# Second branch projection of a two-block transformer by products of 512 and 256 columns with sums on VectorE, and other PSUM banks for the gates and both branches

## The edit

1. `brb` uses `features` through `wide`, as `bra` does: for each feature tile and each of four output tiles, one matmul of 512 columns and one of 256 instead of three of 256. Each group fills four whole banks.
2. DVE adds the halves of each `brb` bank into `tmp` with `sum_out` (16 more reductions in all) and multiplies the sigmoids with `tmp` instead of PSUM.
3. The banks of `bra`, `brb` and `out2` go in one alternation: 0-3 for even groups, 4-7 for odd ones. The last gate group (g = 15) moves to banks 4-5.
4. The waits ahead of each group follow the new banks.

```diff
-               ("gates", 2 * KT), ("bra", 16), ("out2", 16), ...
+               ("gates", 2 * KT), ("bra", 16), ("brb", 16), ("out2", 16), ...
+def gate_bank(g):
+    return 2 * (g % 2) if g < KT - 1 else 4
@@ DVE, gate_sums
-                    sum_out(2 * (g % 2) + m, gates[:, 2 * g + m, :])
+                    sum_out(gate_bank(g) + m, gates[:, 2 * g + m, :])
@@ DVE, first branch
-                    sum_out(4 - 4 * (g % 2) + m, tmp[:, m, :])
+                    sum_out(4 * (g % 2) + m, tmp[:, m, :])
@@ DVE, second branch
                 e.wait_ge(weights_used, b + 4)
+                e.wait_ge(gated, KT + 4 * g)
+                for m in range(4):
+                    sum_out(4 * (g % 2) + m, tmp[:, m, :])
                 e.wait_ge(gate_open, 4 + g + 1)
                 for m in range(2):
                     v = gates[:, KT + 4 * g + 2 * m:KT + 4 * g + 2 * m + 2, :]
-                    e.tensor_tensor(v, v, by_two(ps[:, 4 + 2 * (g % 2) + m, :]), ALU.mult).then_inc(gated, 2)
+                    e.wait_ge(sums_ready, SUMS["brb"] + 4 * g + 2 * m + 2)
+                    e.tensor_tensor(v, v, tmp[:, 2 * m:2 * m + 2, :], ALU.mult).then_inc(gated, 2)
@@ PE, gate_chunks
-                    if ch % 4 == 0 and g >= 2:
+                    if ch % 4 == 0 and g == KT - 1:
+                        e.wait_ge(sw_flipc, PAIRS)
+                    elif ch % 4 == 0 and g >= 2:
                         e.wait_ge(sums_ready, SUMS["gates"] + 2 * (g - 1))
@@ PE, first branch
-                if g == 1:
-                    e.wait_ge(sums_ready, SUMS["gates"] + 2 * KT)
-                elif g >= 2:
+                if g < 2:
+                    e.wait_ge(sums_ready, SUMS["gates"] + 2 * (KT - 1 + g))
+                else:
                     e.wait_ge(sums_ready, SUMS["bra"] + 4 * (g - 1))
-                b = 4 - 4 * (g % 2)
+                b = 4 * (g % 2)
@@ PE, second branch
-                if g == 0:
-                    e.wait_ge(sums_ready, SUMS["bra"] + 12)
-                elif g >= 2:
-                    e.wait_ge(gated, KT + 4 * (g - 1))
-
-                def brb_jobs(kt, whi, wlo, first_, last, g=g):
-                    if g == 0:
-                        e.wait_ge(o2_lo, 4 + kt // 2 + 1)
-                    for m in range(4):
-                        r = three(e, half(4 + 2 * (g % 2) + m // 2, m % 2), whi[:, tok(m)], wlo[:, tok(m)],
-                                  pair[:, 8 + kt, 0], pair[:, 8 + kt, 1], first_ and m % 2 == 0, last)
-                    return r
-                group(e, BASE["brb"] + 4 * g, 4, 2, GW, brb_jobs)
-            e.wait_ge(sums_ready, SUMS["bra"] + 16)
+                e.wait_ge(sums_ready, SUMS["brb"] - 4 + 4 * g)
+                b = 4 * (g % 2)
+                group(e, BASE["brb"] + 4 * g, 4, 2, GW, wide(range(b, b + 4), lambda kt: pair[:, 8 + kt]),
+                      need=None if g else lambda kt: e.wait_ge(o2_lo, 4 + kt // 2 + 1))
@@ PE, output projection
-                if g == 1:
-                    e.wait_ge(gated, 2 * KT)
-                if g:
-                    e.wait_ge(sums_ready, SUMS["out2"] - 4 + 4 * g)
+                e.wait_ge(sums_ready, SUMS["out2"] - 4 + 4 * g)
```

More of the change, by code:

```diff
@@ L138 @@
 for _s, _n in (("out", 12), ("up", 88), ("down", 16), ("qa", 8), ("kva", 2), ("qkb", 16),
-               ("gates", 2 * KT), ("bra", 16), ("out2", 16), ("up2", 88), ("down2", 16)):
+               ("gates", 2 * KT), ("bra", 16), ("brb", 16), ("out2", 16), ("up2", 88), ("down2", 16)):
     SUMS[_s] = N_SUMS
@@ L2231, in gate_chunks @@
                         for m in range(2):
-                            last = features(e, 2 * (g % 2) + m, split_view(hi, c, 4, T)[:, k, tok(m)],
+                            last = features(e, gate_bank(g) + m, split_view(hi, c, 4, T)[:, k, tok(m)],
                                             split_view(lo, c, 4, T)[:, k, tok(m)], px(kt), kt == 0, kt == KT - 1)
```

## What the kernel has to compute

```
ya = sliding_window_attention(qa, ka, va, sinks) @ w_branch_a      # 1024 -> 2048
yb = stick_breaking_attention(qb, kb, vb) @ w_branch_b             # 1024 -> 2048
merged = sigmoid(ga) * ya + sigmoid(gb) * yb
x = x + merged @ w_out
x = x + swiglu(rmsnorm(x) , w_ffn_in, w_ffn_down)
```

## Baseline

| | |
|---|---|
| median of 3 runs | 2608.34 us (2608.03 to 2609.39) |
| the profiled execution, its own time | 2608.45 us |
| span from first to last instruction | 2606.7 us |
| PE busy | 2581.4 us (99%) |
| PE weight loads busy | 2215.0 us (85%) |
| DVE busy | 1763.4 us (68%) |
| ACT busy | 1217.2 us (47%) |
| mean granted TensorE clock | 0.999 of full speed |

### One profiled run, no edit

The page is one execution under the profiler, slowest core; times in us unless marked ns, Lnnn a source line. Parts: engine busy times, 40 slices in busy tenths (PEclk is TensorE's granted clock), DMA queues, the critical chain, the costliest instruction groups (busy, mean ns, idle before and its releaser), DMA issues.

```text
span 2606.7 us, 36354 instructions
## 1 busy us (share of the span) xinstructions
PE 2581.4 (99%) x14864; PEld 2215.0 (85%) x14864; DVE 1763.4 (68%) x2433; ACT 1217.2 (47%) x1602; POOL 33.3 (1%) x30
## 2 busy tenths in 40 slices
PE   8999999999999999999999999999999999999998
PEld 5788778888888888888888888899888888888887
DVE  3377977888888877555666677676766666665444
ACT  4442444455555555444433555545544444444443
POOL 2100000000000000000000000000000000000000
PEclk9999999999999999999999999999999999999999
DMA  9887975667777655555555544465555555555654
GB/s 393 349 311 267 333 245 175 228 222 236 239 237 234 212 192 180 194 193 193 184 190 187 169 138 137 162 191 190 186 192 187 188 192 190 190 187 199 195 193 140
DMA packets 151414, 548.72 MB, mean 211 GB/s; under 512 B 16976, under 2 KB 18896, under 8 KB 150352
## 3 DMA queue, kind: packets, MB, share of 16 engines
q1 hardware_dynamic: 148464, 540.34, 61.3%
q10 hardware_dynamic: 2784, 6.06, 0.8%
HBM read 543.72 MB, written 2.10 MB: 209 GB/s over the span
## 4 chain that ended last, share of the span: by engine, by line
PE 94%; DVE 3%; DMA 1%; ACT 1%; issue 0%; ACTq 0%; SPq 0%; DVEq 0%
PE ps L485 41%; PE ps L484 21%; PE ps L497 5%; PE ps L496 5%; PE ps L495 5%; PE ps L489 3%; PE ps L482 3%; PE ps L490 3%; PE ps L491 3%; PE ps L483 1%; PE ps L1781 1%; DVE lo L437 1%; DVE raw L448 1%; PE ps L2003 1%; PE ps L1972 1%; DMA raw_deep<-in_stream 0%
## 5 line engine op out<-in xcount | busy, mean ns | idle before, releaser
L437 DVE TENSOR_TENSOR lo<-raw,hi 128x1024 fp32r<-128x1024 f32 x815 | 992.6, 1223 | 718.0 <-ACT hi L424 715.9
L485 PE MATMUL ps<-pair,hi 128*128 128x512 f32 x3994 | 1390.7, 392 | 0.0
L424 ACT ACTIVATE hi<-raw 128x1024 fp32r<-128x1024 f32 x815 | 860.5, 1059 | 1057.4 <-PE ps L485 766.7
L484 PE MATMUL ps<-pair,lo 128*128 128x256 f32 x3994 | 1119.4, 280 | 0.1
L485 PEld LDWEIGHTS ps<-pair,hi 128*128 128x128 f32 x3994 | 749.9, 188 | 161.2
L484 PEld LDWEIGHTS ps<-pair,lo 128*128 128x128 f32 x3994 | 749.9, 188 | 6.4 <-issue 2.8
L485 PE MATMUL ps<-hid,hi 128*128 128x512 f32 x688 | 238.7, 392 | 0.0
L484 PE MATMUL ps<-hid,lo 128*128 128x256 f32 x688 | 192.3, 280 | 0.0
L1328 DVE TENSOR_REDUCE tmp<-ps 128x256 f32<-128x512 f32 x244 | 165.4, 683 | 0.4
L485 PEld LDWEIGHTS ps<-hid,hi 128*128 128x128 f32 x688 | 129.2, 188 | 28.4
L448 DVE CUSTOM_DVE_ANT_0 raw<-raw,c_bc 128x1024 f32<-128x1024 f32 x128 | 152.8, 1218 | 0.0
(11 more groups left out here) (358 smaller groups left out, 2580.9 us busy)
## 6 DMA issues: line engine op xcount, KB each, us to landing
raw<-in_stream SPq DMA_DIRECT2D x983, 512.0 KB, 4.2
raw_deep<-in_stream SPq DMA_DIRECT2D x31, 512.0 KB, 10.9
xc<-in_xc SPq DMA_DIRECT2D x4, 1024.0 KB, 7.9
x<-in_x ACTq DMA_DIRECT2D x1, 2048.0 KB, 9.0
c_bc<-in_c_bc SPq DMA_DIRECT2D x1, 1024.0 KB, 10.5
bias<-in_rpb ACTq DMA_DIRECT2D x4, 256.0 KB, 4.8
g_bc<-in_g_bc ACTq DMA_DIRECT2D x1, 1024.0 KB, 4.8
out<-out_sb SPq DMA_DIRECT2D x4, 256.0 KB, 2.7
```

What stands on the lines that cost most here:

```text
L424: e.activation(hi[:, c % R, :], raw_of(p), ACT.Copy).then_inc(hi_ready, 1)
L437: e.tensor_tensor(lo[:, c % R, :], raw_of(p), hi[:, c % R, :].bitcast(F32), ALU.subtract)\
L484: e.matmul(out[:, T:2 * T], wlo, act[:, 0, :], start=False, stop=False)
L485: return e.matmul(out, whi, both_, start=False, stop=last)
```

## On the chip

Change in run time: +0.13%.

The changed kernel takes 2612.0 us (median of 22 runs, 2610.55 to 2614.75) against 2609.06 us for the kernel before (22 runs, 2607.51 to 2610.93) in the same sessions. The medians lie 2.9 us (0.11%) apart; the ratio on record is 1.0013 with a 95% interval of 1.0008 to 1.0019, so the change is slower by 0.08 to 0.19%. The forecast was 3.15 us, 0.12%, and 2611.6 us in all; the 0.4 us between this and 2612.0 is smaller than the drift of the kernel before, whose median was 2608.34 us when the forecast was made. The profiled execution took 2611.45 us with a span of 2609.6 us, 2.9 more than before.

A forecast was written before the change was run, and what follows sets the result against it. PE, busy 99%, was taken as the bound, with the DVE and ACT round setting the second branch's pace after the change: stalls 3.81 less gain 0.66 is +3.15 us, 2608.45 + 3.15 = 2611.6 us, range 2607.6 to 2613.2.

The forecast's parts named there:

- The gain on PE: Second branch: each of four groups shortens from 11.27 to 11.10 us with 64 matmuls instead of 96, 0.66 us in all.
- Four sums: Second branch on DVE: four `sum_out` a group add 2.40 us, as in the first branch.
- The multiply costs the same from SBUF as from PSUM: Second branch on DVE: 683 ns from SBUF against 680 from PSUM, so the swap is costed at 0.
- The chain: Second branch, DVE and ACT: from a group's fourth `lo` to the following group's first `lo`, 6.28 us becoming 8.68.
- a round: Second branch: DVE's cycle per group takes 3.41 + 8.68 = 12.09 us against PE's 11.10, so PE no longer sets the pace.
- A: Start of the first `lo` behind a second-branch group's results; PE can begin that chunk 1.23 us later plus 0.15 restart.
- The stalls: PE waits for the first `lo` behind each second-branch group: 0.30, 0.99, 0.99 and 1.53 us, the last in `out2`; 3.81 in all.
- Everything costed at nothing: New bank waits, late lo parts, the `gated` wait and freed `raw` slots: covered by spare time, 0 us.
- the lag: From `out2` on PE is the bound again, so the net loss of 3.15 us is carried whole to the end.
- The rival of hidden sums: Second branch: sums fit DVE's idle time if a round takes 11.1 us or less, giving 2607.8 us; chance 0.12.
- The rival of the clock: PE falls to 1.2 GHz for one chunk behind the three long gaps, giving 2617.9 us; chance 0.08, including anything doubling the stall.

The follow-up runs named there:

- no_sums: Changed kernel without the 16 second-branch sums; multiplies read the first half of each bank, the other half left out: 2607.85 us, ratio 0.9998 to the kernel before.
- act_early: Changed kernel with the next group's sigmoid (or table load) and one `hi` moved on ACT ahead of the merged rows' roundings: 2608.07 us against 2608.58 before.
- half_sums: Changed kernel with two sums per second-branch group instead of four, the other two tiles left out: 2608.08 us, ratio 0.9998 to the kernel before.
- banks_only: Changed kernel's banks and waits, but second branch by three 256-column matmuls and no sums, as before: 2608.72 us, ratio 1.0001 to the kernel before.
- double_sums: Changed kernel with each of the 16 sums made twice, and one output-projection wait misplaced by error: 2624.96 us, ratio 1.0061 to the kernel before.
- double_sums_2: Changed kernel with each sum made twice and the output projection's first-group wait put right: 2622.71 us, ratio 1.0055 to the kernel before.
- before_sums: Kernel before plus four unread sums ahead of each second-branch group's multiplies, old matmuls and banks kept: 2612.2 us, ratio 1.0014 to the kernel before.

## Afterwards

### Why the prediction was right

- **The gain on PE, 0.66 us.** Right: no_sums, act_early and half_sums give 0.65, 0.66 and 0.65 on the yardstick. In the total times it is too small to be told from nothing.
- **Four sums cost 2.40 us of DVE.** Right: 1747.96 - 1745.57 = 2.39.
- **The multiply costs the same from SBUF as from PSUM.** Right: two take 1.28 us in both traces (L1693 and L1701).
- **The chain becomes 8.68 us, a round 12.09.** Right: 1753.11 - 1744.43 = 8.68, and 12.08 to 12.09 from A to A. The first branch began 0.22 us earlier than before, so the forecast starts become 1753.09, 1765.18, 1777.27 and 1789.90; they are 1753.11, 1765.19, 1777.28 and 1789.91. That ACT's order is a part of it and not DVE's load alone is shown by act_early.
- **The stalls 0.30, 0.99, 0.99, 1.53, in all 3.81.** They were 0.30, 0.91, 0.85 and 1.41, in all 3.47. Two small terms were off. The first matmul behind a gap takes longer (0.31 to 0.32 us to the next start instead of 0.23, and 0.22 instead of 0.12 for the one of 256 columns behind the last gap), which the sum left out; behind the first three gaps this only shortens the next stall, by some 0.08 us. And PE restarted 0.13, 0.14, 0.09 and 0.05 us after the subtraction's end (A plus 1.23), where 0.15 was taken. At the last gap, which alone sets the total, the restart was 0.10 us shorter and the first matmul 0.10 us longer than reckoned. That these cancel is luck; without it the net, 3.18 on the yardstick against 3.15, would be off by 0.1 us.
- **Everything costed at nothing.** Right for the banks and their waits (banks_only, 0.01 us). That the lag is carried to the end whole is right within the scatter: the yardstick differs by 3.18 us, the first branch began 0.22 us earlier, and the spans differ by 2.9.
- **The rival of hidden sums** was wrong by the amount that it named, 1.0 us a round: half_sums takes 2.39 - 1.41 = 0.98 us out of each, and its sums are just hidden. **The rival of the clock** didn't happen here, where PE's idle times are at most 1.25 us, but it is real: PE fell to 1.2 GHz behind idle times of 2.65 us in double_sums and of 3.25 and 3.75 us in double_sums_2. The Trainium skill ("TensorE: Matmul & The Clock Gate", section "The HAM clock gate") says that the slow clock is the default state and that activity releases it. The trace of double_sums_2 agrees in kind: the granted clock is 0.50 over 1803 to 1806 us, behind the idle 3.75 us, and PE is back at 2.4 GHz near 1807.4 us after working without a pause.

The version that beats the changed kernel is act_early, by 3.84 us on the yardstick. Against the kernel before it is 0.66 us better in the trace, but in the times (0.9997, 0.9989 to 1.0006) it can't be told from it.

### What to carry to other kernels

An engine that is busy 75% of a stage has less room than its idle time says: what counts is the slack of a round in the order in which the engines hand work to each other, here 1.58 us where the busy share suggested 2.8. Read it off the timeline as the distance between the same step of two successive rounds, with the waits for the bottleneck engine taken out. Before work is added to such a chain, look for what stands in it only by its place in the list: one sigmoid and the rounding of one weight chunk moved ahead of a wait turned a loss of 3.2 us into the full gain of 0.66 us in the traces.

### What the runs showed of the hardware

The granted clock does not follow the length of a gap alone. Behind an idle time of 1.80 us, and behind those of 1.69 us and less in the second branch of these runs, PE went on at 2.4 GHz. One idle time of 2.65 us (double_sums, before 1756.59) was followed by matmuls at half speed, while one of 2.66 us in double_sums_2 (before 1757.92) was not; the idle times of 3.25, 3.75 and 8.97 us were. A short gap is no guarantee either: in before_sums PE ran at 1.2 GHz from about 24.2 to 27.6 us (all other traces have a granted clock of 1.00 over 20 to 30 us), where its longest idle time since 16 us had been 0.58 us. What set this off is open. It lies ahead of the yardstick and does not enter it. A window of before_sums in that stretch, the granted clock being the number before the DMA share:

```profile
25.00:26.00 1.00, 1.00 (x6) 0.35 (x9) 0.39 (x1) 0.50 (x1) 1.00 (x2) 0.50 1.04 414
```

Windows of double_sums_2 in order:

```profile
1757.00:1761.00 4.00, 3.08 (x18) 2.77 (x19) 4.00 (x4) 2.36 (x3) 0.00 (x0) 1.00 0.54 152
...
1771.00:1775.00 4.00, 2.49 (x10) 2.23 (x11) 3.86 (x4) 2.95 (x4) 0.00 (x0) 0.80 0.35 131
...
1803.00:1806.00 3.00, 3.00 (x11) 2.61 (x10) 2.51 (x3) 0.61 (x1) 0.00 (x0) 0.50 0.75 242
```

A slow stretch in the middle of the branch costs nothing, since PE would have waited for DVE at the end of the group anyhow: behind 1756.59 us in double_sums PE was slow, and its next idle time was 1.69 us, where it was 3.25 us in double_sums_2, which had kept its clock in that group. Only the slow stretch behind the last gap reaches the total. In the traces this is why both runs with doubled sums came out above a count of DVE's work, in double_sums together with the misplaced wait.
